# b_out added to the residual rows in HBM by accumulating transfers, and another order of tables, keys and queries between two layers

### What is the reference?

```python
def odd_mixer(y, cos, sin, w_in, b_in, sinks, w_out, b_out):
    b, s, _ = y.shape
    proj = y @ w_in + b_in
    q, k, v, z = jnp.split(
        proj, [ATTN_WIDTH, ATTN_WIDTH + KV_WIDTH, ATTN_WIDTH + 2 * KV_WIDTH], axis=-1)
    q = partial_rotary(q.reshape(b, s, N_HEADS, HEAD_DIM), cos, sin)
    k = partial_rotary(k.reshape(b, s, N_KV_HEADS, HEAD_DIM), cos, sin)
    v = v.reshape(b, s, N_KV_HEADS, HEAD_DIM)
    attn = sliding_window_gqa_sinks(q, k, v, sinks)
    return (attn * jax.nn.silu(z)) @ w_out + b_out

def reference(...):
    h = x
    ...
            h = h + even_mixer(y, ...)
    ...
            h = h + odd_mixer(y, cos, sin, ...)
    return rms_norm(h, final_norm_g)
```

### Which lines change?

- b_out is no longer a matmul in layer 1. After a block's h rows are stored in layer 0, GpSimd issues a transfer that adds b_out (replicated to 128 rows in HBM) to these rows in HBM; layer 1's load of the rows waits for it. Tiles ones and bo and what built them are gone.
- The query tables and the key tables of a tile are asked for apart from each other and at other places of SyncE's list; those of the first tile right after layer 0's last projection.
- In the first tile the order on TensorE is q0 to q3, k, q4 to q7, v, z, and one projection of the second tile stands ahead of the first scores, not behind them. Steps of the halo block get lags of at most 6 us in the lists.
- The first tile's queries come back from HBM in two transfers, of 128 and of 384 columns; the first scores wait for the first alone.
- The transfer of layer 0's second weight piece is issued right behind the first.

```diff
@@ -150,8 +150,8 @@
 
 
 
-    order = [("k", -1, 0), ("v", -1, 0)] + [("q", 0, j) for j in range(6)] + [("k", 0, 0), ("v", 0, 0)]
-    order += [("q", 0, j) for j in range(6, 8)] + [("z", 0, c) for c in range(4)]
+    order = [("k", -1, 0), ("v", -1, 0)] + [("q", 0, j) for j in range(4)] + [("k", 0, 0)]
+    order += [("q", 0, j) for j in range(4, 8)] + [("v", 0, 0)] + [("z", 0, c) for c in range(4)]
 
     def fills(n):
 
@@ -176,7 +176,7 @@
             period = [("sv", n, 0), ("pt", b, 0), ("op", d, 1), ("sv", n, 1), ("fill", 0, 0), ("fill", 0, 0), ("fa", c, 0),
                       ("sv", n, 2), ("pt", b, 1), ("fill", 0, 0), ("sv", n, 3), ("op", c, 0), ("fill", 0, 0)]
             if n == 0:
-                period.insert(1, ("fill", 0, 0))
+                period.insert(0, ("fill", 0, 0))
             else:
                 fill = fill[1:]
         for what, m, j in period:
@@ -197,8 +197,8 @@
 STEP_US = {"sv": 0.75, "pt": 0.0, "fa": 0.5, "op": 1.95, "k": 1.75, "q": 1.75, "z": 1.75, "v": 1.85}
 
 AFTER = {
-    "k": [("ACT", "kc", 0.1), ("SP", "kx", 0.8), ("POOL", "kr", 3.0), ("ACT", "kd", 14.0)],
-    "q": [("DVE", "rt", 0.1), ("ACT", "qc", 0.1), ("POOL", "qa", 1.7), ("SP", "qd", 1.5)],
+    "k": [("ACT", "kc", 0.1), ("SP", "kx", 0.8), ("POOL", "kr", 3.0), ("ACT", "kd", 14.0), ("SP", "tk", 14.0)],
+    "q": [("DVE", "rt", 0.1), ("ACT", "qc", 0.1), ("POOL", "qa", 1.7), ("SP", "qd", 1.5), ("SP", "tq", 3.0)],
     "v": [("DVE", "vd", 0.1)],
     "z": [("ACT", "zs", 0.1)],
     "sv": [("DVE", "sv", 0.1), ("ACT", "ex", 2.9), ("POOL", "dm", 2.6)],
@@ -223,14 +223,12 @@
             elif two in late:
                 orders["ACT"].append(late[two] + (("ex",) + two,))
         if what == "sv" and j == 0 and i < NB1:
-            if i % 4 == 0:
-                orders["SP"].append((now, no, ("tab", i // 4 + 1, 0)))
             if i % 4 == 1:
                 orders["POOL"].append((now, no, ("kcy", i // 4, 0)))
             if i % 4 == 2:
                 orders["SP"].append((now, no, ("yl", i // 4 + 2, 0)))
             if i == 0:
-                orders["POOL"].append((now, no, ("bo", 0, 0)))
+                orders["POOL"].append((now, no, ("fg", 0, 0)))
                 orders["SP"].append((now, no, ("hl", -1, 0)))
         now += STEP_US[what]
         if what == "sv" and j == 0 and 1 <= i <= NB1:
@@ -248,9 +246,9 @@
                     if j % 2:
                         orders["SP"].append((now + lag + 1.3, no, ("pt", i, j // 2)))
                 continue
-            if name == "rt" and j >= 2 or name == "qc" and j < 2 or name == "qa" and j != 1 or name == "qd" and j == 0:
+            if name == "rt" and j >= 2 or name == "qc" and j < 2 or name in ("qa", "tq") and j != 1 or name == "qd" and j == 0:
                 continue
-            when = now + lag
+            when = now + (min(lag, 6.0) if i < 0 else lag)
             if name == "zs" and (i, j // 4) != (0, 0):
 
                 when = max(when, table)
@@ -358,14 +356,9 @@
...
-    bo = sbuf(a1, "bo", [128, 1024], BF16)
-    ones = sbuf(a1, "ones", [128, 128], BF16)
...
-    brest = zg[:, 2, 0:4, :].rearrange("p c t -> p (c t)").bitcast(F32)
-    bpart = zg[:, 2, 4:6, :].rearrange("p c t -> p (c t)")
@@ -443,6 +436,24 @@
                 e.wait_ge(*sig["ybf"].of(("0", "h")))
             e.dma_start(out=h[:, hslot[b], :], in_=x_ext[HIST + 128 * b:HIST + 128 * b + 128, :]).then_inc(
                 *sig["x%d" % hslot[b]].inc(b))
+
+        def tables_q(i):
+            if i:
+                e.wait_ge(*sig["rt"].of((i - 1, 1)))
+            for g, lo in enumerate((0, 16)):
+                src = table_rows(lo, 8, 128 + 512 * i, 512)
+                e.dma_start(out=tq[:, g, :], in_=custom_ap(src, [[0, 16], [TL, 8], [1, 512]])).then_inc(
+                    *sig["tq%d" % g].inc(i))
+
+        def tables_k(i):
+            t0, n = (0, 128) if i < 0 else (128 + 512 * i, 512)
+            if i >= 0:
+                e.wait_ge(*sig["kb"].of(i - 1))
+            src = custom_ap(table_rows(0, 8, t0, n), [[0, 4], [TL, 8], [1, n]])
+            e.dma_start(out=tk[:, 0, 0:n], in_=src).then_inc(*sig["tk0"].inc(i))
+            for x in range(2):
+                src = custom_ap(table_rows(8 + 8 * x, 8, t0, n), [[0, 2], [TL, 8], [1, n]])
+                e.dma_start(out=tk[16 * x:16 * x + 16, 1, 0:n], in_=src).then_inc(*sig["tk1"].inc((i, x)))
 
         for b in TILE_BLOCKS[0]:
             load_x(b)
@@ -465,35 +476,18 @@
             if (what, i, b) == ("unit",) + last_unit:
 
                 e.wait_ge(*mm.of(("z",) + last_unit))
-                e.dma_start(out=vec[:], in_=vec_d).then_inc(*sig["vecd"].inc(0))
                 e.wait_ge(*sig["ys0"].of(0))
                 e.dma_start(out=yL[:, 1, 0, :, :].rearrange("p k t -> p (k t)"), in_=y1_d[0]).then_inc(
                     *sig["yl4"].inc(-1))
+                for g in range(3):
+                    e.wait_ge(*sig["tb%d" % g].of(0))
+                tables_k(-1)
+                tables_q(0)
+                e.dma_start(out=vec[:], in_=vec_d).then_inc(*sig["vecd"].inc(0))
                 for st in range(4):
                     e.wait_ge(*sig["ys%d" % ((1 + st) % 2)].of(1 + st))
                     e.dma_start(out=yL[:, 0, st, :, :].rearrange("p k t -> p (k t)"), in_=y1_d[1 + st]).then_inc(
                         *sig["yl%d" % st].inc(st))
-
-        def tables(i):
-            t0, n = (0, 128) if i < 0 else (128 + 512 * i, 512)
-            if i < 0:
-                for g in range(3):
-                    e.wait_ge(*sig["tb%d" % g].of(0))
-                e.wait_ge(*mm.of(("z",) + last_unit))
-            else:
-                e.wait_ge(*sig["kb"].of(i - 1))
-                if i:
-                    e.wait_ge(*sig["rt"].of((i - 1, 1)))
-            for g, lo in enumerate((0, 16)):
-                if i >= 0:
-                    src = table_rows(lo, 8, t0, n)
-                    e.dma_start(out=tq[:, g, 0:n], in_=custom_ap(src, [[0, 16], [TL, 8], [1, n]])).then_inc(
-                        *sig["tq%d" % g].inc(i))
-            src = custom_ap(table_rows(0, 8, t0, n), [[0, 4], [TL, 8], [1, n]])
-            e.dma_start(out=tk[:, 0, 0:n], in_=src).then_inc(*sig["tk0"].inc(i))
-            for x in range(2):
-                src = custom_ap(table_rows(8 + 8 * x, 8, t0, n), [[0, 2], [TL, 8], [1, n]])
-                e.dma_start(out=tk[16 * x:16 * x + 16, 1, 0:n], in_=src).then_inc(*sig["tk1"].inc((i, x)))
 
         def load_yL(i):
             for st in range(4):
@@ -505,13 +499,14 @@
         def load_h(n):
             if n >= 5:
                 e.wait_ge(*sig["hs%d" % (n % 5)].of(("out", n - 5)))
-            e.wait_ge(*sig["hs%d" % ((n + 1) % 8)].of(n + 1))
+            e.wait_ge(*sig["hb%d" % ((n + 1) % 4)].of(n + 1))
             e.dma_start(out=h1[:, n % 5, :], in_=h1_d[128 * n:128 * n + 128, :]).then_inc(*sig["x%d" % (n % 5)].inc(("1", n)))
 
-        tables(-1)
         for what, i, j in l1["SP"]:
-            if what == "tab" and i < NT1:
-                tables(i)
+            if what == "tq" and i + 1 < NT1:
+                tables_q(i + 1)
+            if what == "tk" and i + 1 < NT1:
+                tables_k(i + 1)
             if what == "yl" and i < NT1:
                 e.wait_ge(*mm.of(("zl", i - 2, 7)))
                 load_yL(i)
@@ -529,8 +524,6 @@
                 for x in range(2):
                     e.dma_start(out=XP[16 * x:16 * x + 16, 0:n], in_=Kc[16 - 16 * x:32 - 16 * x, 0:n]).then_inc(
                         *sig["xk%d" % x].inc(i))
-                if i < 0:
-                    tables(0)
                 if i == 0:
                     e.wait_ge(*mm.of(("vl", -1)))
                     load_yL(1)
@@ -540,13 +533,19 @@
                     e.wait_ge(*(sig["qad"].of((i, p)) if p < 2 else sig["qcp"].of((i, p))))
                     if i >= 2:
                         e.wait_ge(*sig["qr%d" % (i % 2)].of(i - 2))
+                    if i == 2:
+                        e.wait_ge(*sig["qr2"].of(0))
                     dst = custom_ap(q_d[i % 2, 16 * p], [[512, 8], [4096, 16], [1, 512]])
                     e.dma_start(out=dst, in_=qs[:, p, :]).then_inc(*sig["qd%d" % p].inc(i))
                 if j == 7:
                     for p in range(8):
                         e.wait_ge(*sig["qd%d" % p].of(i))
                     e.wait_ge(*(mm.of(("sc", 4 * (i - 2) + 3, 3)) if i >= 2 else mm.of(("op", 0, 32, 1))))
-                    e.dma_start(out=qT[:, i % 2, :, :], in_=q_d[i % 2]).then_inc(*sig["qr%d" % (i % 2)].inc(i))
+                    if i == 0:
+                        e.dma_start(out=qT[:, 0, :, 0:128], in_=q_d[0, :, :, 0:128]).then_inc(*sig["qr0"].inc(0))
+                        e.dma_start(out=qT[:, 0, :, 128:512], in_=q_d[0, :, :, 128:512]).then_inc(*sig["qr2"].inc(0))
+                    else:
+                        e.dma_start(out=qT[:, i % 2, :, :], in_=q_d[i % 2]).then_inc(*sig["qr%d" % (i % 2)].inc(i))
             if what == "pt":
 
```

(48 more changed lines are left out.)

### What does the profiler show before the change?

The page is one execution under the profiler, slowest core; times in us unless marked ns, Lnnn a source line. Parts: engine busy times, 40 slices in busy tenths (PEclk is TensorE's granted clock), DMA queues, the critical chain, the costliest instruction groups (busy, mean ns, idle before and its releaser), DMA issues.

```text
span 1606.5 us, 30487 instructions; the slowest of 8 cores (1598.8 to 1606.5 us)
## 1 busy us (share of the span) xinstructions
PE 1475.8 (92%) x8776; PEld 722.7 (45%) x8776; DVE 862.5 (54%) x1596; ACT 710.7 (44%) x1399; POOL 539.0 (34%) x923
## 2 busy tenths in 40 slices
PE   3989999999999999999998899768999998999875
PEld 2444444444444444444446444324444444444432
DVE  3346455454464464464455445235776676767663
ACT  3234343343343243253334322235656676676662
POOL 2321121221231231221213231163546645656454
PEclk9999999999999999999999999889999999999987
DMA  7992300201201101102003009463675667566631
GB/s 153 183 184 44 111 1 34 99 1 53 79 1 73 60 14 73 46 14 79 1 16 118 20 7 173 159 180 106 119 187 146 162 172 149 145 176 139 145 99 66
DMA packets 113994, 152.19 MB, mean 95 GB/s; under 512 B 72760, under 2 KB 81688, under 8 KB 109992
## 3 DMA queue, kind: packets, MB, share of 16 engines
q1 hardware_dynamic: 109656, 124.67, 28.8%
q0 software_dynamic: 3744, 25.17, 9.3%
q10 hardware_dynamic: 432, 0.41, 0.1%
HBM read 106.02 MB, written 51.00 MB: 98 GB/s over the span
## 4 chain that ended last, share of the span: by engine, by line
PE 77%; DMA 6%; issue 5%; DVE 4%; ACT 3%; POOL 3%; SPq 1%; DVEq 0%; POOLq 0%; ACTq 0%
PE ps L589 40%; PE ps L669 14%; PE ps L684 10%; PE ps L769 5%; PE ps L596 2%; PE ps L730 2%; DMA y1s<-wpl 2%; DMA tq<-tabd 1%; PE ps L748 1%; DMA PF<-P 1%; ACT P L776 1%; DMA XP<-Kc 1%; PE ps L750 1%; POOL h L1322 1%; DVE ag L916 1%
## 5 line engine op out<-in xcount | busy, mean ns | idle before, releaser
L589 PE MATMUL ps<-yT,we 128*128 128x512 bf16 (+1 forms) x3456 | 695.2, 362 | 4.8 <-DVE yT L916 2.7
L589 PEld LDWEIGHTS ps<-yT,we 128*128 128x128 bf16 x3456 | 321.0, 98 | 362.3 <-issue 10.3
L684 PE MATMUL ps<-yL,w 128*128 128x512 bf16 (+1 forms) x1096 | 257.0, 387 | 11.0 <-DVE rt L919 10.1
L669 PE MATMUL ps<-wo,big 128*128 128x512 bf16 x1056 | 235.0, 381 | 4.0 <-DVE big L916 3.1
L776 ACT ACTIVATE P<-ps,nm 128x128 bf16<-128x128 f32 x512 | 145.1, 374 | 75.1 <-DVE nm L919 74.1
L916 DVE TENSOR_TENSOR h<-ps,h 128x512 f32<-128x512 f32 x130 | 89.8, 691 | 155.6 <-PE ps L669 130.5
L684 PEld LDWEIGHTS ps<-yL,w 128*128 128x128 bf16 x1096 | 104.9, 100 | 131.7 <-issue 23.5
L669 PEld LDWEIGHTS ps<-wo,big 128*128 128x128 bf16 x1056 | 102.6, 98 | 124.0 <-issue 8.3
L1233 POOL TENSOR_TENSOR big<-SW,SZ 128x512 bf16<-128x512 f32 (+1 forms) x72 | 84.8, 1177 | 219.3 <-DVE SW L916 217.7
L919 DVE SCALAR_TENSOR_TENSOR SZ<-SU,cstt,SZ 128x512 f32<-128x512 f32 (+1 forms) x144 | 101.8, 707 | 79.1 <-ACT SZ L776 67.5
L916 DVE TENSOR_TENSOR SU<-ps,SZ 128x512 f32<-128x512 f32 (+1 forms) x72 | 46.6, 647 | 173.5 <-PE ps L589 148.0
(11 more groups left out here) (112 smaller groups left out, 1558.4 us busy)
## 6 DMA issues: line engine op xcount, KB each, us to landing
h<-x_ext SPq DMA_DIRECT2D x33, 512.0 KB, 7.6
h1d<-h SPq DMA_DIRECT2D x32, 512.0 KB, 2.9
h<-h1d SPq DMA_DIRECT2D x32, 512.0 KB, 5.5
out<-h SPq DMA_DIRECT2D x32, 512.0 KB, 3.1
y1d<-y1s SPq DMA_DIRECT2D x33, 256.0 KB, 2.1
yL<-y1d SPq DMA_DIRECT2D x33, 256.0 KB, 4.8
we<-wB POOLq DMA_DIRECT2D x8, 1024.0 KB, 15.5
qd<-qs SPq DMA_DIRECT2D x64, 128.0 KB
```

The lines of the kernel that those rows point to most:

```text
L589: r = e.matmul(out=ps[:, b, 0:n], lhsT=wk[:, kc, :], rhs=src(kc), start=kc == 0, stop=kc == 7)
L669: r = e.matmul(out=ps[:, bk, :], lhsT=big[:, kc, 128 * st:128 * st + 128], rhs=wo[:, kc, 512 * nh:512 * nh + 512], start=o == 0, stop=o == 15)
L684: r = e.matmul(out=ps[:, b, 0:n], lhsT=wk[:, kc, :], rhs=src(kc), start=kc == 0, stop=kc == 7)
```

### How fast was the old version?

| | |
|---|---|
| time, median of 3 runs | 1611.1 us |
| profiled execution, its own time | 1608.04 us |
| its span, slowest core | 1606.5 us |
| spans of the 8 cores | 1598.8 to 1606.5 us |
| busy: TensorE, VectorE, ScalarE, GpSimd | 92%, 54%, 44%, 34% |
| chain that ended last | TensorE 77%, DMA 6%, issue 5%, VectorE 4% |
| share of the DMA engines, 0 to 60 and 120 to 1040 us | 0.87 and 0.19 |
| the same, 1050 to 1060 and 1060 to 1070 us | 1.00 and 0.99 |
| bytes moved | 152.19 MB, mean 95 GB/s |

### What did the forecast say?

The prediction took TensorE to bound the kernel from the change of layers on. From 1611.1 us it took 10.5 (matmuls), 15 (order) and 1.5 (earlier second weight), giving 1584 us, eight in ten between 1571 and 1598.

### What happened to the run time?

New time over old: 1.0075, so slower.

The changed kernel takes 1623.3 us against 1610.8 us before: ratio 1.0075, 95% interval 1.005 to 1.010. It is slower, by about 12 us.

The account below looks back on a forecast made before the run.

Parts of the forecast that it names:

- off the path: Layer 0: the 32 added accumulating transfers, where DMA share is 0.19 between 120 and 1040 us, were charged nothing.
- The strongest way to the other side: Every tile: accumulating transfers in GpSimd's order hold up rstd and gate products by 4 us, weights 10 us; near 1625 us.
- The matmuls' term: Layer 1 on TensorE: removing 64 bias matmuls frees 13.8 us, some going into waits; gain counted 10.5 us.
- The order's term: Change of layers: earlier tables and split queries remove nearly all of 16.5 us TensorE waits; net gain 15 us.

Follow-up runs that it names:

- order part alone: Changed kernel with 64 bias matmuls back and no accumulating transfers; new places of tables, keys, queries and earlier second weight transfer kept; ratio 0.9921 to the kernel before.
- Bias part alone: Kernel before with no bias matmuls but 32 accumulating transfers into the residual rows; tables, keys and queries in old places; ratio 1.0164 to the kernel before.

### Why was the prediction wrong?

The prediction was 1584 us, faster by 27; measured were 1623.3 us, slower by 12.

**Main cause.** Five accumulating transfers, those of the last five blocks, are issued at the change of layers, where the stores, tables, keys and queries on which TensorE waits go through the same DMA engines, at first with the last of layer 1's weights, which land by about 1021 us on the slowest core. With these five left out, and with them GpSimd's waits for the stores of these blocks, the ratio falls from 1.0075 to 0.9926, some 24 us; that is all of the loss and the gain that it hid. The other 27, spread over layer 0, cost little: that kernel is as fast as the one with the order part alone (0.9921), which has no such transfer but still has the 64 matmuls, worth 2.5 us.

**The step that failed: "off the path".** The prediction charged the 32 transfers nothing, because the DMA share is 0.19 between 120 and 1040 us. That is a mean over 920 us. On the slowest core of the changed kernel GpSimd issues the last five between 1008 and 1055 us. Each of them takes 8.1 to 22.1 us to land there, 14.6 in the median, the stores of h 17.8 us (6.0 before, both medians of four), 8 KB copies of keys 14.3 us (1.8 before), and TensorE stands 18.09 us for the last block's normalised rows and 9.02 us behind the queries.

The last but one figure of a row is the DMA share. On the kernel before:

```profile
960.00:1000.00 40.00, 38.62 (x180) 17.44 (x179) 20.07 (x25) 12.32 (x18) 9.63 (x29) 1.00 0.96 161
1000.00:1020.00 20.00, 15.73 (x103) 9.10 (x102) 7.09 (x10) 4.97 (x7) 1.58 (x4) 0.91 0.79 250
1020.00:1040.00 20.00, 13.19 (x74) 6.29 (x73) 2.73 (x4) 4.02 (x7) 3.79 (x5) 0.83 0.27 73
1040.00:1060.00 20.00, 13.61 (x58) 5.65 (x56) 2.53 (x4) 5.35 (x8) 12.70 (x13) 0.86 0.80 253
```

and on the changed kernel:

```profile
1000.00:1020.00 20.00, 20.00 (x112) 9.72 (x109) 4.81 (x7) 6.00 (x9) 3.29 (x7) 1.00 1.03 158
1020.00:1040.00 20.00, 1.91 (x20) 1.79 (x18) 3.41 (x4) 2.29 (x3) 3.50 (x5) 0.63 0.90 193
1040.00:1060.00 20.00, 10.98 (x51) 5.00 (x50) 3.86 (x8) 2.51 (x6) 4.35 (x6) 0.76 0.82 143
```

The first four rows were to be had ahead of the prediction. They show that 0.19 does not hold at the change of layers, but not that the engines are full all through it: between 1020 and 1040 the share was 0.27. A plainer sign was the store of an h block that the kernel before issues at 988.55 us, beside the weights: it landed 21.6 us later, and this is the store that GpSimd must now wait for ahead of the last block's rstd.

The Trainium skill, DMA: Bandwidth & Descriptors, section Queues, rings and completion order, says that each DMA engine takes turns between the queues it has work for, packet by packet, and takes the descriptors of one queue in order. The landing times agree as far as they go: SyncE's 8 KB copies, on a queue of their own, took 14.3 us instead of 1.8 while GpSimd's queue held three accumulating transfers. No run here shows the turns themselves.

**Addition or bytes?** With the 32 transfers as plain copies of the same bytes the ratio was 0.9987: about 14 us of the roughly 24 go with the addition, about 10 with bytes and waits, each give or take 7 us. No run kept GpSimd's waits without the traffic, so bytes and waits are not told apart. A copy landed in 6.8 us, an accumulating transfer in 10.4, in the median of the span.

**The strongest way to the other side had the right mechanism and the wrong extent.** It named GpSimd's waits in order, which hold up rstd, in every tile by 4 us, and ended near 1625 us; a loss of over 2% had a chance of 0.04. The wait did show, but at the change of layers alone: GpSimd stood 19.57 us for one store ahead of the last rstd. Layer 1's weights, which that way had 10 us late, were asked for 2.1 us later in the mean of the cores (10.5 on the slowest). Nor is the wait the whole cause. With the last four transfers moved behind that point the wait of TensorE fell from 18.09 to 4.27 us, and the time did not improve (1.0122): the queries came back late instead, with 21.11 us of wait on the slowest core. That the forecast's number was near the measured time is therefore no merit of its sum.

**The matmuls' term was mis-sized.** It counted 10.5 us of 13.8. With the 64 matmuls gone and nothing in their place the kernel took 2.5 us less (0.9984, interval to 0.9999). The error is the sentence that TensorE bounds the kernel from the change of layers on: a busy share of 93% (410.14 of 440 us) does not say so. With 7 us less of work in those 440 us, from the first to the last transpose of attn it took 485.5 us against 485.7. A block takes some 15.7 us there (485.7 over 31 blocks). What sets this pace was not measured; that it is a loop through several engines is a guess, which the waits for VectorE's gate product and ScalarE's exponentials suggest.

**The order's term was about right.** 15 us were counted for tables, queries and keys, and 1.5 for the earlier second weight; the order part alone, with the earlier weight in it, gave 13 us (0.9921). Layer 0's last output projection ends 1.9 us earlier with it (1005.9 against 1007.8 us, mean of the cores). The stretch from the first layer 1 projection to the first scores shrank from 42.7 to 31.1 us in the mean of the cores, and the following one to the first transpose of attn from 44.4 to 38.8.

**How it adds up.** Bias part alone +26 us, order part alone -13 us, together +13 by the sum and +12 measured. The first is known to about 10 us only, so an effect of the parts on each other up to that size is not excluded. What each does to the stores can be told apart: they land late without the early tables too (29.2, 16.0, 9.9 and 14.5 us on core 3 with the bias part alone), so the accumulating transfers do that. That SyncE is held some 14 us by four loads, and issues the store behind them some 10 us later (998.98 against 988.55 us on core 3), comes with the early tables; the order part alone has it too (14.55 us), and TensorE's wait for the last block's rows stays at 4.3 us on every core there. By stages, in the mean of the cores, the changed kernel against the order part alone: layer 0's end 4.0 us later, from there to the first projection 7.9 us more, from there to the first scores 12.1 us more, the rest within 1.1 us. The 4.0 us go with the 27 earlier transfers, for without the last five they are still there (4.3 us).

### What carries over to other kernels?

Work moved onto an engine or queue that is idle on average must be placed in time: look up the share of that engine in the very stretch where the last, not the typical, piece falls, and how long the transfers there take to land, above all the one that the new step will wait for. A step that waits in order can be only where a crowded resource becomes visible; here, taking the wait away and leaving the traffic moved the cost some 40 us further and saved nothing. And before a removed instruction is priced at its duration, ask whether its engine is what the stretch waits for: 93% busy was not enough.

### What did the runs show of the hardware?

An accumulating transfer of 512 KB from HBM into HBM landed in 10.4 us in the median, a plain copy of the same rows in 6.8 us, a store of the same size from SBUF in about 3 us. While three such transfers and a store were in flight, 8 KB transfers from SyncE took 14.3 us instead of 1.8.

With table transfers ahead of them in its list, four 256 KB loads held SyncE for 14.55 us while it issued them, in the kernel with the order part alone and no accumulating transfer, against 1.99 us with the old order. Why it is held was not tested.

With accumulating transfers spread over layer 0, TensorE showed idle time for which the profile names no releaser, in the tile of one block: 3.7 us a core in the mean, up to 5.4, against 0.1 without them and 0.8 in the kernel before. That instructions come in late there is a guess: the profile lists instruction queues among those of the DMA engines (0.3% and 0.2% of their time in the changed kernel), but no run isolates it.
